# Later first modulation load and a later second modulation block in the FFN's down projection

## What was changed

In SyncE's order the load of a half's first modulation block no longer stands around the loads of the first two down units: it follows the load of the third. On TensorE the second block of a pair moves from the run `rest(1, 0)` to the run `rest(1, 1)`, and the turning of the first kept rows (`block_turn`, only in the last pair of a first half) moves the other way.

```diff
@@ -1125,7 +1125,7 @@
                         def down(half, k2, i, ahead):
 
                             ahead()
-                            if has_mods(half) and k2 + i:
+                            if has_mods(half):
                                 mod(half, k2, i)
@@ -1141,13 +1141,8 @@
                             a, b = down_units(half)
-                            if has_mods(half) and not (half == 0 and early):
-                                mod(half, 0, 0)
                             load_unit(e, a)
                             load_unit(e, a + 1)
-                            if has_mods(half) and half == 0 and early:
-                                mod(half, 0, 0)
-
@@ -1328,9 +1323,9 @@
                             e.wait_ge(dn_snap, 4 * v + 3)
                             product("P4", b1)
-                            rest(1, 0, b1, at=mods(1)).then_inc(c_done, 1)
+                            rest(1, 0, b1, at=block_turn).then_inc(c_done, 1)
                             e.wait_ge(dn_snap, 4 * v + 4)
-                            rest(1, 1, b0, at=block_turn).then_inc(group_done, 1)
+                            rest(1, 1, b0, at=mods(1)).then_inc(group_done, 1)
```

## What the kernel has to compute

```python
mod = (jax.nn.silu(c) @ lp['w_mod'] + lp['b_mod']).reshape(c.shape[0], ADALN_MODS, 1, D_MODEL)
h = modulate(rmsnorm(x, lp['norm_w'][0]), mod[:, 0], mod[:, 1])
x = x + FFN_RES * mod[:, 2] * swiglu(h, lp['ffn1_w_in'], lp['ffn1_w_out'])
h = modulate(rmsnorm(x, lp['norm_w'][1]), mod[:, 3], mod[:, 4])
mix, new = token_mixers(h, ...)
x = x + mod[:, 5] * mix
h = modulate(rmsnorm(x, lp['norm_w'][2]), mod[:, 6], mod[:, 7])
x = x + FFN_RES * mod[:, 8] * swiglu(h, lp['ffn2_w_in'], lp['ffn2_w_out'])
```

## Baseline

| | |
|---|---|
| time, median of 3 | 2438.7 us (2436.08 to 2439.95) |
| the profiled execution | 2438.7 us, span 2437.0 us |
| TensorE busy | 2364.7 us (97%) |
| VectorE busy | 1793.3 us (74%) |
| ScalarE busy | 1110.7 us (46%) |
| DMA, mean share of 16 engines | 37.5%, 117 GB/s |
| loads of `masks` from `w_mod` | 42 of 1536 KB, median 7.0 us from issue to landing |

### One profiled run, no edit

How to read it: one execution, slowest core, us unless ns; L and a number is a source line. 1 busy time by engine, 2 the same in 40 slices (tenths; PEclk the granted TensorE clock), 3 DMA queues, 4 the chain that set the end, 5 groups by cost and what they waited for, 6 DMA issues and landing times. The chain is left out here.

```text
span 2437.0 us, 47171 instructions
## 1 busy us (share of the span) xinstructions
PE 2364.7 (97%) x18831; PEld 2220.2 (91%) x18831; DVE 1793.3 (74%) x3100; ACT 1110.7 (46%) x1867; POOL 11.4 (0%) x43
## 2 busy tenths in 40 slices
PE   7999999999999999999999999999999899999998
PEld 5998998899887999899999989988989789999998
DVE  7885786574877788578778758856668768877875
ACT  5552453342564545245354424524246635543452
POOL 0000000000000000000000000000000000000000
PEclk8999999999999999999999999999999989999998
DMA  8336334532233224723333453364121431333331
GB/s 298 89 118 230 121 106 156 195 99 63 84 111 118 70 70 122 247 89 98 87 84 87 160 195 104 102 217 161 46 91 53 147 99 53 97 91 85 101 89 63
DMA packets 367548, 285.99 MB, mean 117 GB/s; under 512 B 18273, under 2 KB 355479, under 8 KB 366982
## 3 DMA queue, kind: packets, MB, share of 16 engines
q1 hardware_dynamic: 366956, 283.36, 37.5%
q10 hardware_dynamic: 410, 0.18, 0.0%
HBM read 271.71 MB, written 11.79 MB: 116 GB/s over the span
## 5 line engine op out<-in xcount | busy, mean ns | idle before, releaser
L353 PE MATMUL PS<-f_xH,f_wqH 128*128 128x288 f32 x2164 | 642.1, 297 | 4.2 <-issue 3.0
L353 PE MATMUL PS<-f_xL,f_wqH 128*128 128x288 f32 x2164 | 638.4, 295 | 0.0
L353 PE MATMUL PS<-f_xH,f_wqL 128*128 128x288 f32 x2164 | 636.5, 294 | 0.0
L353 PEld LDWEIGHTS PS<-f_xH,f_wqH 128*128 128x128 f32 x2164 | 405.5, 187 | 8.7 <-issue 5.1
L353 PEld LDWEIGHTS PS<-f_xH,f_wqL 128*128 128x128 f32 x2164 | 407.5, 188 | 0.0
L353 PEld LDWEIGHTS PS<-f_xL,f_wqH 128*128 128x128 f32 x2164 | 406.3, 188 | 0.0
L353 PE MATMUL PS<-f_actH,f_wqH 128*128 128x288 f32 x1160 | 349.3, 301 | 0.0
L353 PE MATMUL PS<-f_actH,f_wqL 128*128 128x288 f32 x1160 | 342.5, 295 | 0.0
L353 PE MATMUL PS<-f_actL,f_wqH 128*128 128x288 f32 x1160 | 342.5, 295 | 0.0
L353 PEld LDWEIGHTS PS<-f_actH,f_wqH 128*128 128x128 f32 x1160 | 218.7, 189 | 27.4 <-issue 26.0
L353 PEld LDWEIGHTS PS<-f_actL,f_wqH 128*128 128x128 f32 x1160 | 218.8, 189 | 0.2
(11 more groups left out here) (596 smaller groups left out, 4721.0 us busy)
## 6 DMA issues: line engine op xcount, KB each, us to landing
wslot<-in_ffn_w_in SPq DMA_DIRECT2D x176, 512.0 KB, 5.0
masks<-in_w_mod SPq DMA_DIRECT2D x42, 1536.0 KB, 7.0
wslot<-in_ffn_w_out SPq DMA_DIRECT2D x64, 384.0 KB, 4.2
wslot<-in_w_in SPq DMA_DIRECT2D x48, 512.0 KB, 4.7
wslot<-in_ffn_w_out SPq DMA_DIRECT2D x64, 320.0 KB, 3.4
setup<-in_w_mod SPq DMA_DIRECT2D x6, 1536.0 KB, 12.1
wslot<-in_w_out SPq DMA_DIRECT2D x16, 512.0 KB, 4.2
dec<-in_cache_attn_k SPq DMA_DIRECT2D x16, 384.0 KB, 4.2
```

Source lines behind the costliest of these rows:

```text
L353: ins = e.matmul(outs[j], w, x_hl[j][part], start=(start and w is wh and part == 0), stop=(stop and w is wl), skip_group_check=True)
```

## Forecast, written ahead of the run

TensorE was taken to bound the kernel in the FFN's down stretches. New waits 25, old waits -14, clock 2 and turning 1 gave 14 us, about 5 at median landing; 12 us was taken: 2450.7 us, range 2442 to 2459.

## On the chip

The edit cost 1.1% of the run time.

The changed kernel took 2465.78 us (median of 4, 2462.56 to 2471.82) against 2437.39 us before in the same comparison: ratio 1.011, 95% interval 1.0092 to 1.0129. It is 28 us slower, where 12 us were forecast, and lies above the range of 2442 to 2459 us. The profiled execution took 2460.75 us, its span is 2459.0 us, 22.0 us above the span before. The four executions of the comparison were all slower than that one, at granted clocks of 0.979 to 0.984; five further ones of the same kernel took 2459.15 to 2465.5 us, and the median of all ten is 2463.5 us.

What follows compares the result with a forecast made beforehand.

Steps and rivals of the forecast that it cites:

- The late first load makes new waits: Five FFN halves: first modulation load, issued behind the third down unit's, makes TensorE wait, 6.5 and 4.3 us in two, about 25 together.
- The final figure: Whole kernel: 12 us slower, 2450.7 us, taken between 14 us at upper landing times and about 5 at median landing.
- The five old waits for the second block vanish: First pair of five halves: second block, used 2.8 us later, no longer waits; about 14 us saved.
- the spacing within the pairs: Down stretches: 7 to 9 us from second block's issue to use and 11 us between the two blocks remove five waits.
- the clock: TensorE after the long new waits: granted clock falls (0.72 in the four microseconds after), 2 us more in all than before.
- The turning moved earlier waits for ScalarE's copy: Last pair of each first half: turning of first rows, 2.8 us earlier, may wait; about 1 us in all.
- the forecast's own sum: Whole kernel: 25 - 14 + 2 + 1 = 14 us slower, at the upper end of landing times.
- The rival by which the time would be 2436 us: First loads land in 6 us, new waits 2.5 us each, old waits and clock loss vanish; no chance of its own given.

## Afterwards

### Why the change cost time, and why the forecast had only half of it

The main cause is TensorE standing idle for the first modulation block in each of five halves. With the load of that block put behind the third down unit's, it was issued only 2.9 to 4.2 us before it was wanted and took 7.9 to 9.7 us to land. The five waits sum to 27.4 us; before, these blocks did not wait. About half of that is the neighbour in the queue: with the 6.3 us in which loads well behind a weight load landed in the same trace, the five waits would be some 14 us, an estimate. With only this load moved, the kernel took 2457.56 us against 2435.85 us; with only TensorE's order changed it took 2427.18 us. The late load turned a gain of 8.7 us into a loss of 24.7 to 28.4 us, measured twice.

Point by point:

- The late first load makes new waits: right. The forecast reckoned 25 us; they came to 27.4 us.
- The final figure went back on that: the forecast knew that a weight load stands just ahead, and still took 12 us, between 14 us by those landings and 5 us by the median landing of 7.0 us. The median is over all 42 loads, most of which are issued 1 us or more behind a weight load; of the loads issued directly behind one, those around the down stretches of the kernel before had landed in 7.0 to 9.6 us, and the five landings here averaged 8.9 us. This was the choice of the wrong population.
- The five old waits for the second block vanish: right. They were 14 of the 14.8 us, and the second blocks of the first pairs wait nothing.
- Missed: moving the second block of each pair later puts the last one close ahead of the next block, in the last down units, and so shortens its load's time. Between the two blocks lay 5.8 us of work where it had been 8.6. This cost waits of 1.85 and 1.90 us, and with only TensorE's order changed they stood at the same places (2.28 and 1.92 us). A third new wait of 0.89 us came at a first block of the second pair. The forecast looked at the spacing within the pairs and not at where the sequence ends. Net waits grew by 17.3 us (14.8 to 32.1) where 11 us were forecast.
- Mis-sized: the clock. The forecast put 2 us more than before. All five halves had a stretch of 6.8 us at 1.2 GHz at the wait, where the kernel before had one of 3.4 and one of 6.8 us. The work behind the first block, 11.17 us at full clock, took 12.5 to 13.8 us, in all 10.5 us more; in the kernel before the two stretches cost 4.1 us in the same way. So the clock cost 6.3 us more than before, in place of 2. That idling is its cause was shown by putting idle matmuls in place of the waits, the blocks being no sooner: the clock stayed at 2.4 GHz in all five places, and the kernel took 2456.29 us against 2461.88 us.
- The turning moved earlier waits for ScalarE's copy: right, 0.47 us in three halves, 1.4 us against 1 us forecast.

The sum with measured terms: 17.3 us of waits, 1.4 us of turnings and 6.3 us of clock give 25.0 us, where the forecast's own sum was 14 and its figure 12. Most of the difference to 14 is the waits in the last down units and the one of 0.89 us, set at nothing (4.6 us), the clock (4.3 us) and the longer first waits (2.4 us). The traced executions differ by 22.0 us. Timed again beside the idle matmuls, the change cost 24.7 us (2461.88 against 2437.16); in the first comparison it cost 28.4 us by its four executions, and about 26 us by the median of all ten executions of the changed kernel (2463.5 us). The intervals of the two ratios, 1.0092 to 1.0129 and 1.0084 to 1.0122, overlap, so the 3.7 us between the two comparisons may be chance; no trace shows a cause.

The rival by which the time would be 2436 us (loads landing in 6 us, new waits of 2.5 us each) failed at its condition: no load landed in under 7.9 us.

### What to carry to other kernels

A prefetch is judged at the block it feeds: issue time plus landing time, against the time at which the engine arrives there. Take the landing time from loads that have the same neighbour ahead of them in the queue, not from the median (here 8.9 against 7.0 us). When blocks that share one buffer are respaced, look at every gap, the one across the end of a loop too. A wait of 4 us and more on TensorE was dearer here than its length, by 1.3 to 2.7 us each, because matmuls behind it ran at half clock for a while; and two parts of a change that each shorten the same wait should be tried one by one, since here one alone was a gain of 0.33% that the other hid.

### What was unexpected of the hardware

Of 17 waits of 3.9 us and more in the traces of before, after, the late load alone and the repeated changed kernel, 15 had 6.8 us at 1.2 GHz at or behind them and two had 3.4 us. Of the 14 waits between 1.6 and 3.2 us in all the traces ten had none, but two of 2.11 us, one of 2.26 us and one of 3.19 us had 3.4 us each. Filling a wait with matmuls whose output is thrown away kept the clock at 2.4 GHz for the work behind it: 11.17 us from the first block to the second, in place of 12.5 to 13.9 us, in five halves of five.
